# A routed-expert stage: the gather of the routed rows cut into pieces, with the first expert's tiles between them

## What was changed

The gather takes a list of column groups. Groups 0 to 4 are gathered first, then come the first expert's weights, its first up half, group 5, its first gate half, groups 6 and 7, and its second gate half; the order row follows in bank 1 instead of bank 6, and the second up half comes last. The three waits at the head of the gather are lifted out of it. VectorE runs the copy of the first expert's weights after columns 1 and 3 instead of after all four. ScalarE's order of work and the order of the loads are as they were.

```diff
-                def gather():
-                    pe.wait_ge(s["routed"], 3 * l + 1)
-                    pe.wait_ge(s["xn_hi"], l + 1)
-                    pe.wait_ge(s["xn_lo"], l + 1)
-                    for k in range(KC):
+                def gather(ks):
+                    for k in ks:
...
-                gather()
+                pe.wait_ge(s["routed"], 3 * l + 1)
+                pe.wait_ge(s["xn_hi"], l + 1)
+                pe.wait_ge(s["xn_lo"], l + 1)
+                gather(range(5))
                 pe.wait_ge(s["xg_act"], (KC // 2) * l + 1)
                 weights(0)
-                pe.wait_ge(s["xg_act"], (KC // 2) * (l + 1))
-                order_rows(l, bank[6])
-                pe.wait_ge(s["xg_dve"], (KC // 2) * l + 1)
                 rows("u0", 0, bank[5], 0)
-                gate_up(0)
+                gather((5,))
+                pe.wait_ge(s["w_slot"], NE * l + 1)
+                rows("g0", 0, bank[4], 0)
+                gather((6, 7))
+                rows("g1", 0, bank[4], 1)
+                order_rows(l, bank[1])
+                rows("u1", 0, bank[5], 1)
...
-                for k in (1, 3, 5, 7):
+                for k in (1, 3):
                     expert_input(k)
                 weights(0)
-                order_row(bank[6])
+                for k in (5, 7):
+                    expert_input(k)
+                order_row(bank[1])
```

## The program it belongs to

```python
def second_block(x, ...):
    for l in range(2):
        ...
        x = x + g1 * token_mix(h, ...)
        h = rmsnorm(x, norm2_g[l]) * (1.0 + sc2) + sh2
        x = x + g2 * grouped_moe(h, w_router, router_bias, w_gate[l], w_up[l], w_down[l])

def grouped_moe(h, w_router, router_bias, w_gate, w_up, w_down):
    ...                                   # combine: weights of the chosen two experts of each row
    for e in range(16):
        he = silu(t @ w_gate[e]) * (t @ w_up[e])      # w_gate, w_up: 1024 x 512; w_down: 512 x 1024
        y = y + combine[:, e:e + 1] * (he @ w_down[e])
```

## Baseline

| What | Value |
|---|---|
| time, median of 3 runs | 1600.35 us (1594.3 to 1604.24) |
| span of the profiled execution, first to last instruction | 1595.0 us |
| TensorE busy | 1441.0 us, 90% of the span |
| VectorE busy | 956.8 us, 60% |
| ScalarE busy | 671.1 us, 42% |
| chain that ended last, by engine | PE 73%, DVE 13%, ACT 5%, DMA 5%, issue 3% |
| read from memory | 399.70 MB, 251 GB/s over the span |

### One profiled run, no edit

One profiled execution on the slowest core, in us unless ns is written; L12 is line 12 of the kernel. 1 busy time (PEld: TensorE's weight loads), 2 busy tenths in 40 slices (PEclk: granted clock), 3 DMA queues, 4 the chain that ended last, 5 costly groups with the idle time before them and its releaser, 6 DMA issues.

```text
span 1595.0 us, 27223 instructions
## 1 busy us (share of the span) xinstructions
PE 1441.0 (90%) x10760; PEld 1173.3 (74%) x10760; DVE 956.8 (60%) x1482; ACT 671.1 (42%) x1065; POOL 43.3 (3%) x99
## 2 busy tenths in 40 slices
PE   6999999599999899998898999959999889899994
PEld 6999989459999797987556666639889765565663
DVE  5888857657888845788624443344478863433442
ACT  5444354544444543554234433334355422443331
POOL 3300000000000000000100000000000020000000
PEclk9999999799999999999999999969999989999997
DMA  9799775056999645323369999985443335999995
GB/s 326 267 349 349 275 229 189 5 170 223 353 333 334 220 149 174 110 102 106 106 253 383 417 385 401 393 299 160 148 142 110 106 107 204 405 400 397 392 395 217
DMA packets 159794, 401.98 MB, mean 252 GB/s; under 512 B 6410, under 2 KB 102396, under 8 KB 143324
## 3 DMA queue, kind: packets, MB, share of 16 engines
q1 hardware_dynamic: 158768, 398.81, 68.9%
q10 hardware_dynamic: 380, 1.08, 0.2%
q0 software_dynamic: 560, 0.88, 0.2%
HBM read 399.70 MB, written 1.05 MB: 251 GB/s over the span
## 4 chain that ended last, share of the span: by engine, by line
PE 73%; DVE 13%; ACT 5%; DMA 5%; issue 3%; ACTq 0%; DVEq 0%; SPq 0%
PE bank L1432 15%; PE bank L1311 8%; PE bank L1508 7%; PE bank L1516 6%; PE bank L1444 6%; PE bank L1299 6%; PE bank L1334 5%; DMA sb_ring<-in_w_up 3%; PE bank L1567 3%; PE bank L1360 3%; DVE sb_w_lo L2270 2%; PE bank L1556 2%; PE bank L1582 1%; DVE sb_w_lo L2175 1%; PE bank L1845 1%
## 5 line engine op out<-in xcount | busy, mean ns | idle before, releaser
L1432 PE MATMUL bank<-sb_hT_hi,sb_w_hi 128*128 128x256 f32 x704 | 199.0, 283 | 3.1 <-DVE sb_hT_lo L2152 2.2
L1432 PE MATMUL bank<-sb_hT_lo,sb_w_hi 128*128 128x256 f32 x704 | 197.4, 280 | 0.0
L1432 PE MATMUL bank<-sb_hT_hi,sb_w_lo 128*128 128x256 f32 x704 | 197.1, 280 | 0.0
L2196 DVE TENSOR_TENSOR sb_w_lo<-sb_ring,sb_w_hi 128x1024 fp32r<-128x1024 f32 x128 | 151.2, 1223 | 63.1 <-ACT sb_w_hi L818 63.0
L818 ACT ACTIVATE sb_w_hi<-sb_ring 128x1024 fp32r<-128x1024 f32 x128 | 128.8, 1055 | 115.3 <-PE bank L1432 114.9
L2175 DVE TENSOR_TENSOR sb_w_lo<-sb_ring,sb_proj_hi 128x1024 fp32r<-128x1024 f32 x100 | 117.9, 1220 | 62.2 <-ACT sb_proj_hi L798 62.0
L1508 PE MATMUL bank<-sb_ring,sb_arena 128*32 128x128 f32 (+1 forms) x2304 | 139.5, 319 | 6.0 <-DMA sb_ring<-in_w_gate 4.0
L1432 PEld LDWEIGHTS bank<-sb_hT_hi,sb_w_hi 128*128 128x128 f32 x704 | 133.3, 189 | 5.1 <-issue 4.3
L1311 PE MATMUL bank<-sb_w_lo,sb_hT_hi 128*128 128x256 f32 x480 | 134.8, 281 | 0.0
L1432 PEld LDWEIGHTS bank<-sb_hT_lo,sb_w_hi 128*128 128x128 f32 x704 | 134.3, 191 | 0.7
L798 ACT ACTIVATE sb_proj_hi<-sb_ring 128x1024 fp32r<-128x1024 f32 x100 | 101.0, 1064 | 76.9 <-PE bank L1299 34.8
(11 more groups left out here) (549 smaller groups left out, 2957.7 us busy)
## 6 DMA issues: line engine op xcount, KB each, us to landing
sb_ring<-in_w_up SPq DMA_DIRECT2D x64, 1024.0 KB, 7.6
sb_ring<-in_w_gate SPq DMA_DIRECT2D x64, 1024.0 KB, 7.8
sb_ring<-in_w_down SPq DMA_DIRECT2D x64, 1024.0 KB, 8.1
sb_ring<-in_w_in SPq DMA_DIRECT2D x46, 1024.0 KB, 5.4
sb_ring<-in_ffn_w_in SPq DMA_DIRECT2D x44, 1024.0 KB, 9.3
sb_arena<-in_ada_w SPq DMA_DIRECT2D x32, 1280.0 KB, 7.2
sb_ring<-in_ffn_w_out SPq DMA_DIRECT2D x22, 1024.0 KB, 8.3
sb_ring<-in_w_out SPq DMA_DIRECT2D x12, 1024.0 KB, 4.9
```

The lines of the kernel that those rows point to most:

```text
L1432: ins = mm(bank[4 + 2 * p + b][:, jj * SEQ:(jj + 1) * SEQ], w[wp][:, k, jj * P:(jj + 1) * P], h_parts[hp][:, k, :], start=k == 0 and m == ...
L2196: ins = tt(w_lo[:, slot, c], ring[:, slot, c], w_hi[:, q % 2, c].bitcast(F32), ALU.subtract)
```

## Forecast, written ahead of the run

The prediction took the stream of expert weights to bound the routed stage: a first load 5.5 to 6 us later, less about 1 us, leaves some 5 us per layer; two layers give 1600 + 10 = 1610 us, range 1600 to 1617.

## Timing with the edit

New time over old: 1.0063, so slower.

The kernel with the change takes 1610.46 us (median of 7 runs, 1604.49 to 1613.77) against 1598.48 us for the kernel before (7 runs, 1591.76 to 1604.24). The ratio on record is 1.0063, with a 95% interval of 1.0042 to 1.0084. So the change costs 10 us by the ratio and 12 us by the medians, 5 to 6 us for each layer. The profiled execution took 1612.85 us and shows a span of 1611.0 us.

What follows compares the result with a forecast made beforehand.

Steps and rivals of the forecast that it cites:

- The order row gates the loads, and it moved back: Head of the routed stage: order row near 815.6 us instead of 809.1, next expert's first load 5.5 to 6 us later.
- The stall in front of the second gate half: First expert's second gate half, needing all eight column groups, waits about 1.1 us for VectorE's last scaling of 0.81 us.
- A stream that is full passes a late start on: Routed stage: expert-weight loads keep DMA engines at busy share 1.00, 397 GB/s, so the first load's issue time counts.
- I gave back 1 us for each layer: Start of the next expert's loads: three slots are free by then, the stream fills faster, recovering about 1 us.
- 10 us in all: Whole kernel: some 5 us for each of two layers, 1600 + 10 = 1610 us.
- the 5 us taken for each layer: Each layer's routed stage: first load 5.5 to 6 us later, less about 1 us given back, leaving some 5 us.
- The rival, that TensorE holds the stage and the stream catches up: Routed stage: TensorE's work and slots coming free set the time; small remainder, about 1600 us; no separate chance given.

## Looking back

### Why the prediction was right

The prediction said 1610 us, and 1610.46 us was measured. That the two agree to half a microsecond is luck: the base of 1600 us was the median of three runs, where seven gave 1598.48 us, and runs of one kernel spread over some 10 us. What was right is the mechanism and the size of it, 10 us forecast against 10 us by the ratio and 12 us by the medians. Its steps, one by one:

**The order row gates the loads, and it moved back.** This is the main cause, and it held. The queue that issues the loads waits for the order row (the numbers that say which expert comes next) before it may fetch any tile of the next expert, and the change put the order row behind three tiles of the first expert and behind the whole gather. In the old kernel the order copy was done 1.57 us ahead of the first load, which waited for a slot of the ring; with the change it is the order copy that the load waits for. The forecast had the first load go out 5.5 to 6 us later; it was 6.4 us in layer 0 and 5.9 us in layer 1. With nothing but the order row moved back in the old kernel the first load was 4.3 to 4.4 us late and the kernel took 0.41% longer (interval 0.26 to 0.56%). With the order row one tile further back still, it was 7.6 to 7.9 us late and the kernel took 0.95% longer, part of which may come from a stop of TensorE of 3.63 us, with 5 us at a granted clock of 0.50 behind it. The Trainium skill says in "DMA: Bandwidth & Descriptors", under "Anatomy of one DMA — SWDGE (gpsimd) path", that the engines which move the data do not wait on semaphores, and that such a wait is held on the issuing sequencer before dispatch. That section is about loads issued from GpSimd, and these are issued from SyncE; for this queue the trace agrees: the queue itself waited 40.6 us for the order copy, against 32.5 us before, and issued the first load 0.96 us behind the copy's end.

**The stall in front of the second gate half.** That tile needs all eight column groups, and the change puts it straight behind the gather of the last one, so TensorE waits there for VectorE to scale it. The forecast was 1.1 us; it was 0.95 us in both layers. It costs twice: while the order row stands behind it, it delays the order row, and with the order row moved early it still delays the freeing of the ring's slots. With the order row early and the stall kept, the kernel took 0.39% longer (0.23 to 0.56%), though its first load went out 1.6 us earlier than in the old kernel; with the last three groups gathered in one piece, so that the stall and one of the two cuts were gone, it took 1.0005 times the old time (0.9984 to 1.0026). The prediction didn't say that this second cost would remain without the first. The two costs, 0.41% and 0.39%, are more together than the 0.63% of the whole, and they are no terms of one sum: with the change the first four loads go out within 1.5 us (816.90 to 818.35 us), and the queue waited 0.3 us in all for slots among them, so slots that come free late cost next to nothing there by themselves. By the first load about 4.4 us are the order row's place and 1.5 to 2 us the stall and the cut gather.

**A stream that is full passes a late start on.** This held. Up to the end of the stage TensorE waits for loads, in every profile, and the last tile that waits for one starts 4.3 and 7.2 us later with the change than before. In 100 us of the loaded stretch the busy share of the DMA engines was 1.00 before and 0.99 after, at 397 and 400 GB/s. I gave back 1 us for each layer, since three slots are free when the loads begin. 40 us behind the first gather matmul the stream was 2.4 and 2.1 MB short, which at 420 GB/s, the rate of the 20 us that begin 4 us behind the first load, is 5.8 and 5.0 us: 0.6 to 0.9 us of the late start had been made up. "Perfetto Trace Analysis" of the Trainium skill, section "Roofline", states about 435 GB/s for the 16 DMA engines of a core together; the traces agree so far that these 20 us reach 421 and 420 GB/s in the two layers, where the old kernel's reached 410 and 407, so there is little to catch up with. (Single microseconds read higher, up to 459 GB/s.)

**10 us in all.** The ratio times 1598.48 us makes 10.1 us, with an interval of 6.7 to 13.4 us, and the medians differ by 12 us, so the 5 us taken for each layer were about right; the late start was a little longer than forecast.

**The rival, that TensorE holds the stage and the stream catches up.** It didn't happen, although TensorE is 92% busy there as well: with the change, too, TensorE waited for loads at the end of the stage. Bringing ScalarE's silu of the first expert forward by 3.6 us, and the product behind it by 1.9 us, gave nothing back: 1.0074 times the old time, against 1.0063 with the change as it was.

What stays open: how much of the 5 to 6 us for each layer the two costs have each, to better than their intervals, and how much of the whole goes with TensorE's granted clock. The runs with the change have a mean granted clock of 0.954, 19 runs of the old kernel taken for the experiments one of 0.957; within one kernel the slower runs have the lower clock, some 0.8 us for each 0.001 over all these runs. By that estimate 2 to 3 us may belong to the clock, and no run shows whether it is cause or consequence.

### What to carry to other kernels

When a queue of loads is the limit, look at what its first load waits for, and don't put work in front of that; here a first load 6 us late became 4.3 and 7.2 us at the end of the two stages, though the engines had the same instructions to execute. There was nothing to fill with pieces either: TensorE ran the old order without a hole to speak of, and the new order made one of 0.95 us, because a tile that needs all column groups came straight behind the last of them. And once the first gate is opened, ask for the next one: here it was the freeing of ring slots, and a first load 1.5 to 2 us earlier than in the old kernel gained nothing (1.0005 times the old time).

### What the runs showed of the hardware

TensorE's clock moved the end of the stage. The stretch from the last tile that waits for a load to the first addition into x, 95 matmuls in the records, took 8.52 us at a granted clock of 1.00 (2.4 GHz) in one profile and 14.47 us at 0.50 (1.2 GHz) in that of another kernel, where this work is the same.

Switching ScalarE to the silu table took 1.28 us, and the silu began 1.30 us behind the start of that load, in the kernel with the change (817.58 to 818.88 us). The load stands in ScalarE's order where the silu does, but doesn't share the silu's wait: with the silu moved in front of the order row's wait the table was loaded at 812.47 us, in idle time, 3 us before the silu's input was there. "ScalarE: Activation LUTs" of the Trainium skill, section "What ACT_TABLE_LOAD costs", gives about 1283 ns for the load, with which the trace agrees, and another 1380 ns for a drain, of which these traces show nothing.
